# Expert weights stored in the order in which the partitions take them

## The diff under test

The host stores each expert matrix so that all rows which one partition takes lie one behind the other, 4096 floats of each partition; before, row `k*128 + p` of a matrix went to partition `p`, and a partition's rows lay 128 rows apart. The load then copies one piece of 16 KB into each partition. Size, order, places and waits of the loads are as they were.

```diff
                 n, (W, src) = PLACES[nm], weights[nm]
                 if x >= n:
                     sp.wait_ge(sem(nm + "_ps"), LAST[x - n] + 1)
-                w = src[0, e:e + 1] if isinstance(e, int) else src[0, bass.ds(e, 1)]
-                sp.dma_start(W[x % n], w.rearrange("a (k p) n -> p (a k) n", p=P)).then_inc(sem(f"w{nm}{x % n}"), 16)
+                w = src[e:e + 1] if isinstance(e, int) else src[bass.ds(e, 1)]
+                sp.dma_start(W[x % n].rearrange("p k n -> p (k n)"), w.rearrange("a p m -> (a p) m")) \
+                  .then_inc(sem(f"w{nm}{x % n}"), 16)
...
+    for n in ("w_gate", "w_up", "w_down"):
+        w = a[n][0]
+        arrays[n] = w.reshape(E, w.shape[1] // P, P, w.shape[2]).transpose(0, 2, 1, 3).reshape(E, P, -1)
```

More of the change, by code:

```diff
@@ L547, in load_more @@
                     for W, src in ((WG, i_["w_gate"]), (WU, i_["w_up"]), (WD, i_["w_down"])):
-                        sp.dma_start(W[0], src[0, bass.ds(e, 1)].rearrange("a (k p) n -> p (a k) n", p=P)) \
+                        sp.dma_start(W[0].rearrange("p k n -> p (k n)"), src[bass.ds(e, 1)].rearrange("a p m -> (a p) m")) \
                           .then_inc(sem("o_w"), 16)
```

## The computation

```python
def routed_moe(x, w_router, router_bias, w_gate, w_up, w_down):
    ...
    # gates: best of 4 groups, then the top 2 of its 4 experts
    h = jax.nn.silu(jnp.einsum("btd,edf->btef", x, w_gate)) * jnp.einsum("btd,edf->btef", x, w_up)
    h = h * gates[..., None].astype(h.dtype)
    return jnp.einsum("btef,efd->btd", h, w_down).astype(x.dtype)
```

## Where the time went without the edit

| | |
|---|---|
| median of 3 runs | 935.21 us (933.46 to 937.78) |
| the profiled execution: time, span | 932.85 us, 930.8 us |
| TensorE busy | 788.5 us (85%) |
| chain that ended last, TensorE's share | 77% |
| chain that ended last, DMA's share | 4% |
| queue of the expert loads (q1), all its transfers | 61216 packets, 132.68 MB |
| all DMA packets, those under 8 KB | 68728, 68404 |
| loads of gate, up, down: median from issue to landing | 14.8, 20.4, 11.6 us |

### One profiled run, no edit

How to read it: one execution, slowest core, us unless ns; L and a number is a source line. 1 busy time by engine, 2 the same in 40 slices (tenths; PEclk the granted TensorE clock), 3 DMA queues, 4 the chain that set the end, 5 groups by cost and what they waited for, 6 DMA issues and landing times.

```text
span 930.8 us, 15542 instructions
## 1 busy us (share of the span) xinstructions
PE 788.5 (85%) x6833; PEld 479.5 (52%) x6833; DVE 350.1 (38%) x648; ACT 178.5 (19%) x392; POOL 53.1 (6%) x64
## 2 busy tenths in 40 slices
PE   5999999999997899879999729999999599699500
PEld 4777676666796799746454414444334233233100
DVE  1000377777456556357564371000000000000058
ACT  1221244344132222413000100110000000000000
POOL 0020000000000000031400010000000000000040
PEclk8999999999899999989999759999999799899755
DMA  9381120000420000000696075399999979993672
GB/s 317 110 339 45 55 69 23 23 0 1 181 39 3 15 4 4 3 1 9 186 388 247 18 272 204 125 340 340 337 335 390 392 290 382 394 370 113 218 245 79
DMA packets 68728, 160.72 MB, mean 173 GB/s; under 512 B 12644, under 2 KB 15204, under 8 KB 68404
## 3 DMA queue, kind: packets, MB, share of 16 engines
q1 hardware_dynamic: 61216, 132.68, 40.3%
q0 software_dynamic: 4912, 17.83, 5.4%
q10 hardware_dynamic: 2532, 9.21, 2.5%
HBM read 140.50 MB, written 19.24 MB: 172 GB/s over the span
## 4 chain that ended last, share of the span: by engine, by line
PE 77%; DVE 10%; issue 4%; DMA 4%; ACT 3%; POOL 1%; POOLq 0%; SPq 0%; ACTq 0%; DVEq 0%
PE ps L1199 20%; PE ps L667 15%; PE ps L1222 10%; PE ps L1078 7%; PE ps L876 2%; PE ps L860 2%; PE ps L894 1%; PE ps L1185 1%; PE ps L848 1%; PE ps L714 1%; DVE arena L1689 1%; DMA arena<-in_w_down 1%; PE ps L823 1%; PE ps L686 1%; PE ps L1134 1%
## 5 line engine op out<-in xcount | busy, mean ns | idle before, releaser
L1199 PE MATMUL ps<-arena 128*32 128x512 f32 (+2 forms) x800 | 184.5, 597 | 1.1 <-ACT arena L1518 1.1
L667 PE MATMUL ps<-arena 128*128 128x256 f32 (+1 forms) x640 | 164.0, 414 | 0.6 <-ACT arena L1281 0.6
L667 PEld LDWEIGHTS ps<-arena 128*128 128x128 f32 x640 | 121.1, 192 | 35.6 <-ACT arena L1281 0.8
L1199 PEld LDWEIGHTS ps<-arena 128*32 128x32 f32 (+2 forms) x800 | 68.3, 140 | 108.3 <-issue 106.7
L1222 PE MATMUL ps<-arena 128*32 128x512 f32 (+2 forms) x400 | 97.8, 626 | 27.9 <-issue 18.3
L1222 PEld LDWEIGHTS ps<-arena 128*32 128x32 f32 (+2 forms) x400 | 35.3, 145 | 81.8 <-issue 81.8
L2051 DVE TENSOR_TENSOR arena<-arena,ps 128x512 f32<-128x512 f32 x13 | 9.0, 689 | 178.7 <-PE ps L1199 178.7
L1078 PE MATMUL ps<-arena 128*128 128x512 f32 (+1 forms) x160 | 69.8, 593 | 0.0
L2057 DVE COPY arena<-ps 128x512 f32<-128x512 f32 x13 | 9.0, 692 | 115.9 <-PE ps L1222 115.9
L1078 PEld LDWEIGHTS ps<-arena 128*128 128x128 f32 (+1 forms) x160 | 28.0, 178 | 37.8 <-issue 37.2
L876 PE MATMUL ps<-arena 64*64 64x64 f32 x672 | 28.7, 220 | 4.7 <-DVE arena L1779 4.5
(11 more groups left out here) (315 smaller groups left out, 995.8 us busy)
## 6 DMA issues: line engine op xcount, KB each, us to landing
arena<-in_w_gate SPq DMA_DIRECT2D x16, 2048.0 KB, 14.8
arena<-in_w_up SPq DMA_DIRECT2D x16, 2048.0 KB, 20.4
arena<-in_w_down SPq DMA_DIRECT2D x16, 2048.0 KB, 11.6
arena<-in_win SPq DMA_DIRECT2D x20, 512.0 KB, 3.6
expert_rows<-arena ACTq DMA_DIRECT2D x13, 512.0 KB, 8.0
expert_rows<-arena POOLq DMA_DIRECT2D x12, 512.0 KB, 8.9
arena<-in_wo SPq DMA_DIRECT2D x1, 4096.0 KB, 12.8
arena<-in_x_prompt ACTq DMA_DIRECT2D x4, 512.0 KB, 7.3
```

What stands on the lines that cost most here:

```text
L667: ins = mm(ps[:, bank_of[part, ct], 0:n], ring[:, ct % RING, k, :], xT[:, k, lo:lo + n], start=k == 0, stop=k == KT - 1)
L1199: ins = mm(ps[lo:hi, bank, :], xgT[b % 2][:, k, lo:hi], W[x % 3][:, k, :], start=k == 0, stop=k == KT - 1)
```

## Measured

Run time went down by 1.1%.

| | before | after |
|---|---|---|
| median of 8 runs | 932.76 us | 922.24 us |
| ratio (95% interval) | 1 | 0.9894 (0.9863 to 0.9926) |
| profiled execution, span | 930.8 us | 921.3 us |
| 700 to 740 us of the span: GB/s, TensorE busy | 392, 30.24 us | 425, 35.27 us |
| first, second, third wait | 9.76, 8.51, 9.94 us | 4.73, 4.81, 9.00 us |

The account below looks back on a forecast made before the run. It took the expert stage to be bound by TensorE and by three waits for down matrices, the first two set by transfer rate. Gains of some 4, some 6 and about 1 us made 11 us: 924 us, range 912 to 933.

Parts of the forecast that it names:

- What bounds the stretch: Expert stage: the first two waits before down products are paid to transfer rate (366 GB/s, DMA share 0.98), not late start.
- The rate: Expert stage's mixed stream: 6 to 10% faster with 16 KB pieces, from the output projection's 418 and 394 GB/s against 366.
- The first wait: Before a down product, 9.76 us: some 4 us shorter, from the 47 us of saturated stream that end in it.
- The second wait: Before a down product, 8.51 us: some 6 us shorter, from the 78 us between the first wait and the second.
- The third wait: Before a down product, 9.94 us, after a transfer held until its buffer was free: about 1 us shorter.
- The other side: Other queues: 16 KB pieces hold DMA engines longer, gathers and stores land later, transposes wait; 941 us, chance 0.05 for slower.

## Looking back

### Why the prediction was right in its size, and where its sum was off

It forecast 924 us, and 922.24 was measured, against 932.76 before. The cause of the gain is the length of the pieces, the runs of bytes that a load copies as one: TensorE stands still before three of the down products until a down matrix has landed, and the first two of these waits end sooner because longer pieces move faster. In the 40 us around the first wait the DMA engines, busy all the time, moved 392 GB/s with pieces of 2 and 4 KB, and 425 with pieces of 16 KB. With the new order in memory but a gap behind each 2 or 4 KB, so that the pieces are short again, they moved 392, and the kernel took 932.2 us, the time of before.

**What bounds the stretch.** The prediction said that TensorE's waits before two down products were paid to the transfer rate and not to a late start. With 16 KB pieces, but each load held back until the load two ahead of it had landed, the issue of the first awaited load began 5.4 us ahead of the wait instead of 11.8. The two waits were still 4.85 and 4.87 us (9.76 and 8.51 before the change, 4.73 and 4.81 after), the time 924.7 us. So the rate sets them, and the long issues of SyncE before the change, 3.47 us in the median for an up matrix and 0.38 after, set nothing there.

**The rate.** It took 6 to 10% as gain of the stream, from the one matrix with long pieces, the output projection's, whose 4 us windows showed 418 and 394 GB/s where the expert stage moved 366 over 100 us. Measured are 8.4% (392 to 425 GB/s); with 4 KB pieces for all three matrices it was 409, about half of the way. That the size came out is luck in part. The 366 held a pause of the stream; against the 392 of the saturated stretch the same two windows are 7% and under 1% faster. And after the change, which left that matrix alone, they show 442 and 426, so they were too short to carry a few per cent.

In the 40 us around the first wait every kernel here moved 392 to 425 GB/s. The Trainium skill ("DMA: Bandwidth & Descriptors", "Specifications") gives a fabric ceiling of 435 GB/s and some 358 GB/s as one core's share of the memory. The measured rates are above the second throughout, and close to the first with the long pieces; windows of 2 us read up to 460, but they are too short to set against it.

The step in memory between the pieces of a partition, 256 or 512 KB before the change, is not what slowed them: with gaps that leave no such step the short pieces moved at 392 GB/s too. The Trainium skill ("DMA: Bandwidth & Descriptors", "Latency and other measured facts") tells of copies that slow when the rows of the partitions lie 2 to 8 MiB apart, at powers of two. The steps here are smaller and lie within a partition, so no run here shows that.

**The first wait.** Forecast 4 us shorter, measured 5.0. The stretch of the stream that ends in it fell from 47.3 to 42.3 us; 3.8 us of that are rate. The other 1.2 are a row gather that is issued 0.3 us after the wait begins: with the shorter wait 0.5 MB of it land behind the awaited matrix instead of ahead of it. The prediction had no such term.

**The second wait, the term that was mis-sized.** Forecast 6 us shorter, because the prediction took all 78 us between the first wait and the second as saturated; measured 3.7. The stream pauses in between: SyncE stands from 743.7 to 764.3 us at a down matrix whose place is not free, the engines' share is 0.00 from 762 to 764 us, and from 760 to 780 us of the kernel before it is 0.79:

```profile
760.00:780.00 20.00, 20.00 (x92) 7.52 (x94) 1.74 (x3) 2.04 (x4) 0.12 (x1) 1.00 0.79 283
```

What the stream gained ahead of the pause was lost in it; after the change the share is 0.00 from 756 to 758 us. Only the 43.3 us from 767 us to the end of the second wait counted, and they became 39.65. The mean share of 0.98 that the prediction read over 100 us hid this; 20 us windows would have shown it.

**The third wait.** Forecast 1 us shorter, measured 0.94: one down matrix of 2 MB that can only be issued when its place comes free. In the two runs that left the down matrix in 4 KB pieces and made only those of gate and up longer, 4 and 16 KB, it stayed at 10.10 and 9.90 us, so this part belongs to the down matrix's own pieces.

The three terms sum to 9.7 us where 11 were forecast. The span of the profiled execution fell by 9.5 us, the median by 10.5. The sum is near because one term was too small and another too large. The forecast also started from 935.21 us, the median of three runs of the kernel before, where eight gave 932.76; these 2.5 us are more than the 1.8 between forecast and measurement.

**The other side.** Long pieces might have held up the row gathers and the stores on other queues. The stores on ScalarE's queue did get slower, 8.0 to 10.5 us in the median, but no wait came of it: TensorE's only wait for gathered rows, the first block's, is 4.9 us, where it was 5.1.

### What to carry to other kernels

Where a stream of weights saturates the DMA engines, compare GB/s in windows of equal, full DMA share: a rate that differs between loads of different piece length may be there to be had, as here, and it takes only another layout of weights that nobody else reads. Compare over tens of microseconds: two 4 us windows of an unchanged load read 418 and 394 GB/s in one kernel and 442 and 426 in the other. Make the pieces long in all matrices of the stream; gate and up alone gave some 60% of what the waits lost, and 4.5 of the 10.5 us. Count the gain once for each stretch between two pauses of the stream, not over the whole stage, and only if a stretch ends in a wait.

### What the hardware showed that was not expected

The product after a wait costs about the same extra time whether the wait is 9.76 or 4.73 us. TensorE's granted clock falls within both, and the product starts at half, the lower of the two levels (1.2 and 2.4 GHz). Windows of the kernel after, from the start of the first wait (length, PE busy, granted clock, DMA share, GB/s):

```profile
721.90:724.00 2.10, 0.05 (x1) 1.00 1.07 460
724.00:726.60 2.60, 0.00 (x0) 0.55 0.99 421
726.60:729.00 2.40, 2.32 (x6) 0.50 1.00 425
729.00:731.00 2.00, 2.00 (x7) 0.50 0.93 391
731.00:733.00 2.00, 2.00 (x12) 0.97 1.06 444
```

The same of the kernel before, at the start of the product:

```profile
732.60:735.00 2.40, 2.33 (x6) 0.50 1.03 384
735.00:737.00 2.00, 2.00 (x8) 0.52 1.05 390
737.00:739.00 2.00, 2.00 (x12) 1.00 1.03 384
```

In both the product begins at 0.50 and ends at the full clock; it takes 9.18 and 9.27 us, against 6.87 to 7.05 without a wait. Halving a wait gave back none of this. In all six kernels the first two products behind a wait took 8.82 to 10.07 us, after waits of 10.16 to 4.73 us; the two longest, 10.07 and 9.90, stand behind waits of 4.87 and 4.85.

The gain of a piece saved becomes smaller towards the longest, but how much smaller depends on the stretch that is read. An expert's 6.29 MB at the 392, 409, 424 and 425 GB/s of the 40 us windows take 16.0, 15.4, 14.8 and 14.8 us with 2560, 1536, 768 and 384 pieces: 0.6 to 0.7 ns for each piece saved down to 768, and next to nothing beyond. Over the stretches that end in the second wait the same four kernels moved 388, 406, 418 and 423 GB/s, which gives some 0.7, 0.6 and 0.5 ns. So the last step is small but not shown to be nothing; all of these are estimates from the rates of a mixed stream and not measurements of the piece by itself.
